# Norm sums by eight products with ones instead of four and additions, with changes of order around them

### Which function is being tuned?

```python
# x: (8, 4096, 1024) f32, two layers
for l in range(2):
    h = rms_norm(x, norm1_g[l])
    proj = h @ w_in[l]                        # u_a | v_a | val_b | gate_b, 512 columns each
    a_out = spatial_gating(u_a, v_a, ...)     # gelu, LayerNorm, 128x128 causal mixing in chunks
    b_out = conformer_conv(val_b, gate_b, ...)  # val * sigmoid(gate), causal conv of 31, LayerNorm, silu
    x = x + concat(a_out, b_out) @ w_out[l]
    h = rms_norm(x, norm2_g[l])
    f = square(relu(h @ w_ff1[l]))            # 1024 -> 4096
    x = x + f @ w_ff2[l]                      # 4096 -> 1024
return rms_norm(x, final_g)

def rms_norm(x, g):
    return x * rsqrt(mean(x * x, axis=-1) + 1e-6) * g
```

### What does the change do?

The changes of `added` replace the additions by products for the final norms and for the first norms of odd i. In i = 2 and 3 three of the four VectorE products of a half of quarter 0, and the square of c21, go to ScalarE. In i = 0 the squares and norm of the second half move ahead of the last gate, two gated groups run together, and products into an unused bank are put between weight chunks. The first weight of the feed-forward part waits in i = 0 and 1 for gather 1 instead of gather 3, and two stores move ahead. The bank order of the last quarter, one sum of tiles, and the order of the normed tiles among the additions to X change.

```diff
--- before.py
+++ after.py
@@ -48,6 +48,14 @@
 
 def sums_made(i, which):
     return i < LI if which == 1 else LI <= i < 2 * LI
+
+
+def relus_on_vector(i):
+    return 1 if LI <= i < 2 * LI else 4
+
+
+def c21_on_scalar(i):
+    return LI <= i < 2 * LI
 
 
 def quarter_fills(i, q):
@@ -321,8 +329,8 @@
 
     def f_event(i, q, tt, hc):
         if first_in_seven(q):
-            return ("fa" if tt else "f", i, q, tt, hc)
-        return ("f" if hc < 4 else "fa", i, q, tt, hc)
+            return ("fa" if tt or (hc >= 4 and c21_on_scalar(i)) else "f", i, q, tt, hc)
+        return ("f" if hc < relus_on_vector(i) else "fa", i, q, tt, hc)
 
     def f_free(i, q, tt, hc):
         if q == 0:
@@ -332,7 +340,7 @@
         return ("ff2", i, q - 1, tt, 7)
 
     def added(i, n, tt):
-        return tt == 1 if n == "n2" else n == "nf" or i % LI > 0
+        return tt == 1 and n == "n2"
 
     NADD = 4
 
@@ -446,6 +454,27 @@
                                        start=(dc == 0), stop=(dc == 7))
                     if dc == 7:
                         mm.then_inc(*C.tick("proj", 0, tt, gi))
+                if dc < 7:
+                    keep_busy(4)
+
+        def keep_busy(n):
+            for k in range(n):
+                pe.matmul(bank(7), lhsT=ONESB[:], rhs=sqbuf("u", 0), start=True, stop=True)
+
+        def gated_pair():
+            sv, sg = slot_of(0, "wi", 2), slot_of(0, "wi", 3)
+            for gi in range(2):
+                proj_banks[(0, 1, gi)] = (next_bank(), next_bank())
+                claim(proj_banks[(0, 1, gi)][0], "glu", 0, 1, gi)
+                claim(proj_banks[(0, 1, gi)][1], "tanh", 0, 1, gi)
+            for dc in range(8):
+                on.wait_ge("h", 0, "n1", 1, dc)
+                for gi in range(2):
+                    for b, s in zip(proj_banks[(0, 1, gi)], (sv, sg)):
+                        mm = pe.matmul(bank(b), lhsT=W[:, s, dc, gi * 128:(gi + 1) * 128], rhs=H[:, dc, tsl(1)],
+                                       start=(dc == 0), stop=(dc == 7))
+                    if dc == 7:
+                        mm.then_inc(*C.tick("proj", 0, 1, gi))
 
         def v_mm(i, tc):
             s = slot_of(i, "wi", 1)
@@ -539,7 +568,7 @@
         def ff1_mm(i, tt, hc):
             s = slot_of(i, "w1", 0, hc // 4)
             weights_in(i, "w1", 0, hc // 4)
-            b = take(*(("f" if hc < 4 else "relu"), i, 0, tt, hc))
+            b = take(*(("f" if hc < relus_on_vector(i) else "relu"), i, 0, tt, hc))
             ff1_bank[(i, 0, tt, hc)] = b
             for dc in range(8):
                 on.wait_ge("h", i, "n2", tt, dc)
@@ -585,7 +614,7 @@
 
         def p1(i, q, j):
             weights_in(i, "w1", q, 0)
-            b = seven_bank[("a", i, q, j)] = take("f", i, q, 0, 4 + j)
+            b = seven_bank[("a", i, q, j)] = take("relu" if c21_on_scalar(i) else "f", i, q, 0, 4 + j)
             multiply(b, block(i, 1, q, "a11", j), tile(0, 0), True).then_inc(*C.tick("product", "p1", i, q, j))
 
         def p2(i, q, j):
@@ -766,13 +795,16 @@
         pe.matmul(bank(0)[:, 0:128], lhsT=SEL[:], rhs=SEL[:], start=True, stop=True).then_inc(*C.tick("selmm"))
         on.wait_ge("ones")
         norm_sum(0, "n1", 0, "u")
+        keep_busy(10)
         for i in range(NL):
             more, last = has_more(i), is_last(i)
             set_banks([0, 1, 2, 3, 4, 5])
             if i == 0:
                 gated_first(0)
-                gated(0, 0, 3)
+                gated_value(0, 0, 3)
                 norm_sum(0, "n1", 1, "v")
+                gated_gate(0, 0, 3)
+                gated_pair()
             for gi in range(4 if i else 0):
                 gated_value(i, 0, gi)
                 if gi == 1 and i % LI:
@@ -780,7 +812,7 @@
                 elif gi == 1:
                     norm_sum(i - 1, "nf", 1, "v")
                 gated_gate(i, 0, gi)
-            for gi in range(4):
+            for gi in range(0 if i else 2, 4):
                 gated(i, 1, gi)
             if i == 0:
                 on.wait_ge("cbs")
@@ -879,7 +911,7 @@
                 seven_main(i, q + 1)
             ff2_behind_seven(i, 3)
             idle.clear()
-            idle.extend((4, 5, 0, 1, 2, 3))
+            idle.extend((5, 2 if i < LI else 4, 0, 1, 2, 3, 4, 5))
             for dco in range(8):
                 ff2_mm(i, 3, 1, dco)
                 if last and dco == 1:
@@ -942,7 +974,7 @@
             if free is not None:
                 on.wait_ge(*free)
             if prev["seven"]:
-                on.wait_ge("f", *prev["seven"], 0, 7)
+                on.wait_ge(*f_event(*prev["seven"], 0, 7))
             act.activation(out=ns, in_=bank(6 + tt), func=AF.Ln, bias=EPSC[:], scale=1.0 / D).then_inc(*C.tick("ln", i, n, tt))
             on.wait_ge("ln", i, n, tt)
             act.activation(out=ns, in_=ns, func=AF.Exp, scale=-0.5).then_inc(*C.tick("rstd", i, n, tt))
@@ -1043,7 +1075,7 @@
                 on.wait_ge("cnorm", i, 3)
             v = relu_slots[k % 4]
             act.activation(out=v, in_=bank(ff1_bank[(i, 0, tt, hc)]), func=AF.Relu).then_inc(*C.tick("relu", i, 0, tt, hc))
-            if hc >= 4:
+            if hc >= relus_on_vector(i):
                 on.wait_ge("relu", i, 0, tt, hc)
                 on.wait_ge(*f_free(i, 0, tt, hc))
                 act.activation(out=Fb[:, tt, hc, :], in_=v, func=AF.Square).then_inc(*C.tick("fa", i, 0, tt, hc))
@@ -1066,8 +1098,8 @@
             elif q > 1:
                 on.wait_ge("fa", i, q - 1, 1, 4 + j + 2)
             else:
-                on.wait_ge("f", i, 0, 1, 3)
-                on.wait_ge("fa", i, 0, 1, 7)
+                on.wait_ge(*f_event(i, 0, 1, 3))
+                on.wait_ge(*f_event(i, 0, 1, 7))
             if q == 3 and has_more(i) and j == 0:
                 on.wait_ge("ss", i + 1, "n1", 0)
             act.activation(out=part("s5", j), in_=bank(seven_bank[("b", i, q, j)]),
@@ -1091,13 +1123,20 @@
         def relu_c21(i, q, j):
             on.wait_ge("product", "p4", i, q, j)
             if j >= 2:
-                on.wait_ge("f", i, q, 0, 4 + j - 2)
+                on.wait_ge(*f_event(i, q, 0, 4 + j - 2))
             elif q > 1:
-                on.wait_ge("f", i, q - 1, 0, 4 + j + 2)
+                on.wait_ge(*f_event(i, q - 1, 0, 4 + j + 2))
             else:
                 on.wait_ge("h", i, "n2", 1, 7)
             act.activation(out=part("rc", j), in_=bank(seven_bank[("a", i, q, j)]),
                            func=AF.Relu).then_inc(*C.tick("relu", i, q, 0, 4 + j))
+
+        def square_c21(i, q, j):
+            if c21_on_scalar(i):
+                on.wait_ge("relu", i, q, 0, 4 + j)
+                on.wait_ge(*f_free(i, q, 0, 4 + j))
+                act.activation(out=Fb[:, 0, 4 + j, :], in_=part("rc", j),
+                               func=AF.Square).then_inc(*C.tick("fa", i, q, 0, 4 + j))
 
         def seven_relu(i, q):
             copy_s1(i, q, 0)
@@ -1110,9 +1149,11 @@
                 copy_s5(i, q, j)
                 relu_c21(i, q, j - 1)
                 copy_s2(i, q, j)
+                square_c21(i, q, j - 1)
             square_of_sum(i, q, "s2", "c12", 3)
             square_of_sum(i, q, "s5", "c22", 7)
             relu_c21(i, q, 3)
+            square_c21(i, q, 3)
             prev["seven"] = (i, q)
 
         def n2_rstd(i, tt):
@@ -1124,11 +1165,11 @@
         for i in range(NL):
             more, last = has_more(i), is_last(i)
             for gi in range(4):
-                tanh(i, 0, gi)
                 if i == 0 and gi == 3:
                     for dc in range(8):
                         square(0, "n1", 1, dc, xs, "v")
                     rstd1(0, 1)
+                tanh(i, 0, gi)
                 if i % LI and gi == 0:
                     rstd1(i, 1)
             if i and l_of(i) == 0:
@@ -1484,6 +1525,8 @@
                                      op1=ALU.mult).then_inc(*C.tick("f", i, q, 0, j))
 
         def c21(i, q, j):
+            if c21_on_scalar(i):
+                return
             on.wait_ge("relu", i, q, 0, 4 + j)
             on.wait_ge(*f_free(i, q, 0, 4 + j))
             dve.tensor_tensor(out=Fb[:, 0, 4 + j, :], in0=bank(seven_bank[("a", i, q, j)]), in1=part("rc", j),
@@ -1572,9 +1615,9 @@
                 f_sum(i, q, 1, 3)
                 c21(i, q, 3)
                 v1(i, q, 3)
-                f_sum(i, q, 4, 3)
                 u(i, q, 0)
                 u(i, q, 1)
+                f_sum(i, q, 4, 3)
                 v2(i, q, 0)
                 u(i, q, 2)
                 u(i, q, 3)
@@ -1630,10 +1673,10 @@
                 on.wait_ge("product", "p3", i - 1, 3, 3)
             dve.tensor_copy(out=GP[:, :, :, 0:HALO], in_=TAIL[:, l]).then_inc(*C.tick("halo", i))
             for gi in range(4):
-                gate(i, 0, gi)
                 if i == 0 and gi == 3:
                     for dc in range(8):
                         norm_h(0, "n1", 1, dc, xs)
+                gate(i, 0, gi)
```

(48 more changed lines are left out.)

### What does the profiler show before the change?

How to read it: one execution, slowest core, us unless ns; L and a number is a source line. 1 busy time by engine, 2 the same in 40 slices (tenths; PEclk the granted TensorE clock), 3 DMA queues, 4 the chain that set the end, 5 groups by cost and what they waited for, 6 DMA issues and landing times.

```text
span 2650.2 us, 39784 instructions; the slowest of 8 cores (2637.7 to 2650.2 us)
## 1 busy us (share of the span) xinstructions
PE 2536.0 (96%) x12389; PEld 1196.0 (45%) x12389; DVE 1772.6 (67%) x2856; ACT 1152.0 (43%) x1937; POOL 150.3 (6%) x256
## 2 busy tenths in 40 slices
PE   5989999999999899999999999999999999999997
PEld 1534445444454344544445444454445444454443
DVE  4755568555667886578766777567776677656876
ACT  3542355423555225542455434363444633445324
POOL 2010000100000000000000000000000000000000
PEclk9999999999999999999999999999999999999999
DMA  8799966998563334343356334342445624333322
GB/s 185 174 202 201 182 140 167 212 215 194 206 223 124 147 120 159 108 171 120 145 197 207 136 119 166 121 152 99 180 155 185 224 96 152 143 99 133 144 103 96
DMA packets 156985, 417.43 MB, mean 158 GB/s; under 512 B 9712, under 2 KB 87664, under 8 KB 124656
## 3 DMA queue, kind: packets, MB, share of 16 engines
q0 software_dynamic: 73504, 231.75, 31.8%
q1 hardware_dynamic: 83280, 183.14, 21.4%
HBM read 350.89 MB, written 110.10 MB: 174 GB/s over the span
## 4 chain that ended last, share of the span: by engine, by line
PE 82%; DVE 8%; DMA 4%; issue 4%; ACT 2%; DVEq 0%; POOL 0%; SPq 0%; ACTq 0%; POOLq 0%
PE ps L582 27%; PE ps L739 13%; PE ps L546 8%; PE ps L528 6%; PE ps L488 4%; PE ps L429 4%; PE ps L457 4%; PE ps L420 4%; PE ps L676 2%; DMA W<-w_ff 2%; PE ps L467 2%; PE ps L685 2%; PE ps L666 2%; PE ps L405 2%; DVE X L1536 1%
## 5 line engine op out<-in xcount | busy, mean ns | idle before, releaser
L1536 DVE TENSOR_TENSOR X<-ps,X 128x512 f32<-128x512 f32 x504 | 340.5, 689 | 110.8 <-PE ps L582 66.2
L739 PE MATMUL ps<-F,W 128*128 128x512 bf16 x1792 | 395.3, 380 | 7.8 <-DVE X L1606 7.8
L582 PE MATMUL ps<-H,W 128*128 128x512 bf16 x1536 | 368.9, 379 | 0.0
L1059 ACT ACTIVATE SQ<-ps 128x512 f32<-128x512 f32 x96 | 57.3, 597 | 607.0 <-PE ps L582 607.0
L739 PEld LDWEIGHTS ps<-F,W 128*128 128x128 bf16 x1792 | 175.3, 98 | 221.6 <-issue 11.8
L1606 DVE TENSOR_TENSOR X<-ps,X 128x512 f32<-128x512 f32 x224 | 152.5, 689 | 140.1 <-PE ps L739 139.8
L546 PE MATMUL ps<-H,W 128*128 128x512 bf16 x1024 | 229.5, 384 | 14.7 <-DMA W<-w_ff 12.4
L582 PEld LDWEIGHTS ps<-H,W 128*128 128x128 bf16 x1536 | 149.7, 98 | 181.8 <-issue 0.9
L528 PE MATMUL ps<-MIX,W 128*128 128x512 bf16 x1024 | 226.2, 379 | 2.1 <-DVE MIX L1378 2.1
L582 PE MATMUL ps<-VN,W 128*128 128x512 bf16 x768 | 197.2, 379 | 0.0
L1227 DVE SCALAR_TENSOR_TENSOR H<-X,PV,NSD 128x512 bf16<-128x512 f32 x208 | 145.3, 746 | 64.6 <-ACT NSD L948 64.6
(11 more groups left out here) (148 smaller groups left out, 3577.4 us busy)
## 6 DMA issues: line engine op xcount, KB each, us to landing
W<-wbd POOLq DMA_DIRECT2D x162, 1024.0 KB, 7.3
wbd<-W SPq DMA_DIRECT2D x56, 1024.0 KB, 11.3
W<-w_ff POOLq DMA_DIRECT2D x32, 1024.0 KB, 29.3
W<-tapd SPq DMA_DIRECT2D x24, 1024.0 KB, 5.6
X<-xT SPq DMA_DIRECT2D x64, 256.0 KB, 13.9
outT<-X SPq DMA_DIRECT2D x16, 1024.0 KB, 4.3
W<-std POOLq DMA_DIRECT2D x30, 512.0 KB, 5.9
MIX<-xT SPq DMA_DIRECT2D x48, 256.0 KB, 7.2
```

Of the source, the lines that this page charges most:

```text
L582: mm = pe.matmul(bank(b), lhsT=lhs[kc], rhs=rhs[kc], start=start and kc == 0, stop=kc == 3, skip_group_check=True)
L739: mm = pe.matmul(bank(b), lhsT=W[:, s, hc, (dco % 4) * 128:(dco % 4 + 1) * 128], rhs=Fb[:, tt, hc, :], start=first and hc == hcs[0], stop= ...
L1536: dve.tensor_tensor(out=xs(dco, tt), in0=bank(b), in1=xs(dco, tt), op=ALU.add).then_inc(*done)
```

### How long did it take before?

| | |
|---|---|
| measured, median of 3 | 2652.27 us |
| the profiled execution's own time | 2651.31 us |
| span of its slowest core | 2650.2 us |
| spans of the 8 cores | 2637.7 to 2650.2 us |
| TensorE busy | 2536.0 us (96%) |
| VectorE busy | 1772.6 us (67%) |
| ScalarE busy | 1152.0 us (43%) |
| DMA, 160 to 240 us / 240 to 350 us / 662 to 1325 us | 1.06 / 0.98 / 0.43 of the 16 engines |

### Did it help?

Faster: a run takes 1.3% less time than it did.

The changed kernel takes 2618.28 us (median), before it 2652.27 us: a ratio of 0.9868 with a 95% interval of 0.985 to 0.9886, or 34 us less. The profiled execution took 2616.76 us. Executions in which one die ran at a lower clock are left out of all ratios and comparisons here.

A forecast was written before the change was run, and what follows sets the result against it. TensorE, busy 96% of the span, was taken to bound the kernel. The terms +15 - 2 - 10 - 8 - 12 summed to -17 us, giving 2635 us, range 2620 to 2649.

The forecast's parts named there:

- norms: Final norms and four odd layers' first norms: 64 more TensorE products, +15 us with dummy products; additions leaving VectorE, -2 us.
- the early weight: First feed-forward product: its two waits for W, 12.4 us, nearly go as half that weight starts behind gather 1; -10 us.
- the start: Start of the kernel: second half's squares first and four products per H tile cut TensorE's wait and slow products; -8 us.
- VectorE's lag: Waits of L666 for X and F and of L739 for X: about two fifths of 30 us go, -12 us.
- The feared other side: First two layers, held by transfers, give back gains: about 10 us off against 15 added, about 2657 us; slower, chance 0.05.

### Why the prediction had the direction right and half of the size

The forecast was 2635 us (2620 to 2649), a gain of 17 us; measured were 2618.28 us, a gain of 34 us, just below the range. Its sum had five terms: norms +15 with the dummy products and -2 back, the early weight -10, the start -8, VectorE's lag in the second half of the feed-forward part -12.

**The main cause of the gain** is that VectorE no longer holds TensorE up in the feed-forward parts, so that its waits there are shorter and the half clock behind them is gone. Between the end of the first feed-forward product and the end of the last quarter i = 1, 2, 3 and 5 lost 20.0 us together, net of the products that the norms put there. Most of it is the work that moved from VectorE to ScalarE in i = 2 and 3: with the three products and the c21 squares back on VectorE, and nothing else changed, the feed-forward parts of these two block-layers took 13.2 us more. VectorE had a backlog of products, sums of F and sums of weights there, and with the work back on it TensorE waited up to 3.3 us for an addition to X and up to 2.1 us for a square.

**The step that failed most: VectorE's lag, -12.** The place was right and the size wrong. The rows listed 30 us of waits of the second product and of the last quarter, and the prediction took two fifths of them, for no reason that a row gave. With the norms' additions and VectorE's old order in the last quarter put back, so that this term stands alone, these parts took 1445.9 us against 1471.8 of the kernel before: -25.9 us. In the mean of the cores TensorE's idle time in them fell from 39.1 to 21.0 us, and what its products lost at the half clock from 7.6 us to nothing. So the waits alone gave 18 us, half as much again as the forecast, and the clock nearly 8, which the forecast left out. On the slowest cores of the two profiles the waits of the last quarter (7.8 us) went wholly, those for F (8.3) wholly, and those of the same product for X went from 13.7 to 10.7.

**What was missing from it: many long waits were paid for twice.** Behind many waits of 2 to 7 us the granted clock fell to half, 1.2 instead of 2.4 GHz, while TensorE had work again: in the kernel before, four products behind a wait of 3.63 us took 1.86 us instead of 1.02. The prediction priced the waits alone. Over the whole kernel TensorE's products lost 15.4 us per core this way before and 2.6 us in the changed kernel, over a third of the gain. Dummy products that filled four of the waits in the kernel before, shortening none of them, made it 0.28% faster (ratio 0.9972, 0.9961 to 0.9983), 7.4 us on the slowest core and 4.7 us in the mean of the cores. The mean clock of the dies went from 0.991 and 0.992 to 0.997 in the changed kernel. The page "TensorE: Matmul & The Clock Gate" of the Trainium skill, Part 1, says that the engine's clock gate has these two rates and follows how busy the engine was lately; the trace agrees (0.66 to 0.87 in the windows at the waits, 1.00 in the same ones once filled).

**The norms, +15 - 2: too dear.** The products themselves are as priced, 64 x 0.2155 = 13.8 us. But with the additions and VectorE's old order in the last quarter put back the feed-forward parts and boundaries took 5.4 us less, not 13: in that form VectorE had made TensorE wait at the boundary from an even to an odd block-layer (0.8 us shorter now at each, in spite of four products more, 0.86 us), and in part in i = 3 and 5. The prediction counted only the waits for H, of which it took 2 us back. The -5.4 is also no fixed price: with the old order of banks the products gained 1.3 us against the additions. The dummy products at the start were not measured by themselves.

**The start, -8: right in size.** 74.7 us became 67.2 in the mean of the cores. The squares of the second half began 3.8 us earlier in that mean (2.1 us on the slowest cores, 44.09 instead of 46.16), and 32 products ran at 0.22 us each while the tiles of H came in, where eight had run at 0.65. This rests on the two traces; it was not undone by itself, so what the new order and the dummy products each gave is not shown.

**The early weight, -10: a third too much.** On the measured pair the output projection and first feed-forward product of i = 0 and 1 lost 6.8 us (mean of the cores): the first product itself lost 11.8 us, its waits and the half clock behind them, but the gathers, which now share the DMA engines with the weight, made the output projection 1.8 and 3.1 us longer. With the weight behind gather 3 again the same parts took 135.6 us, 7 to 9 us more than the 126.4 to 128.8 us of the other runs on that chip with the early weight. The feared other side, that the first two layers give back what they gain because their DMA is busy at about 1.0, didn't come: with the weight put back or not, the parts behind it took the same time within 0.1 us.

Corrected, the sum reads: VectorE's lag with its half clock -25.9, norms with VectorE's order in the last quarter +5.4, start -7.5, early weight -6.8, the rest +0.2, together -34.6 us in the mean over the cores. What the moved sum of F tiles did was not run alone. In i = 4, 6 and 7, with the additions put back, 0.7 to 0.9 us less than before are left for it, and the order of banks had no part in that, as they took the same with the old one.

### What carries over to other kernels?

Price an idle stretch of TensorE as the wait plus what runs at half clock behind it. Whether the half clock comes differs from core to core and place to place, so read the granted clock behind each wait of 2 us or more on several cores. Work added to the bounding engine costs full price only where it never waited nearby: look at who made it wait at the place where the work goes. When two changes cure the same wait, undoing one of them shows nothing; undo both before calling either useless.

### What did the runs show of the hardware?

Products that no one uses made the kernel faster: 76 of them in four waits gave 7.4 us on the slowest core by holding the granted clock at 1.00 behind these waits. A wait of 2.1 us can be followed by slowed products; this is TensorE's timeline of the kernel before in i = 3, where the four products of L685 took 1.91 us (1.03 elsewhere):

```profile
1241.94 0.90 PE L666 MATMUL ps<-F,W 128*128 128x512 bf16 x2 [2.11 <-DVE F L1489]
1242.64 1.91 PE L685 MATMUL ps<-U,W 128*128 128x512 bf16 x4
```

All 8 cores slowed there. But with dummy products in the 3.3 us wait some 50 us earlier the same wait of 2.1 us, not itself filled, left the pace alone on six of the 8, and of the 40 other waits of 2.0 to 2.1 us in the kernel before (all cores, behind the start) only 9 were followed by slowed products:

```profile
1234.75 0.59 PE L673 MATMUL ps<-F,W 128*128 128x512 bf16 x2 [2.12 <-DVE F L1500]
1235.18 1.02 PE L692 MATMUL ps<-U,W 128*128 128x512 bf16 x4
```

The lines are of the kernel with the dummy products, core 0. Waits of up to 1.2 us, the longest in the feed-forward parts of the changed kernel, left the pace alone on every core. And a stretch that hangs on transfers from HBM differed from one job to the next by more than some effects under study: the start took 67.2 us in the first and 68.9 to 69.2 us in the later ones with the same code there, while the feed-forward parts of the changed kernel, in which the half clock never came, agreed within 0.1 us where their code was the same.
